# A three-layer block: a new head, convolution pieces spaced three to four gate jobs, and a layer norm folded and moved behind the pooled jobs

## The chip, the cores and the metric

One core of a Trainium2 chip runs the whole program in one launch. The metric is the device time of one execution in microseconds (us), as the median of several runs. TensorE (PE) multiplies, ScalarE (ACT), VectorE (DVE) and GpSimd (POOL) work on elements, and SyncE (SP) issues the transfers from HBM.

## The reference

For 256 tokens of width 1024 in float32, a first block is computed (three mixers side by side: attention over selected tokens, attention over compressed, selected and windowed keys, and a state-space mixer; then a feed-forward net with a squared ReLU), then a second block of two layers and a final norm. The parts that the change touches:

```python
def rmsnorm(x, g):                      # head of both blocks, final norm
    return x * lax.rsqrt(jnp.mean(x * x, -1, keepdims=True) + EPS_RMS) * g

def even_mixer(h, ...):                 # first layer of the second block
    a_val, a_glu, a_gate, b_val, b_gate = jnp.split(h @ w_in, 5, axis=-1)
    u = a_val * sigmoid(a_glu)
    u = causal_depthwise_conv(u, conv_w, conv_b)        # 31 taps
    u = silu(layernorm(u, ln_g, ln_b))                  # over 1024 channels
    ya = u * silu(a_gate)
    d = multiscale_pool_diff(b_val)                     # windows 2, 4, 8, 16
    yb = (group_matmul(d, pool_w) + pool_b) * pool_scale * silu(b_gate)
    return concatenate([ya, yb]) @ w_out
```

## The kernel before

Activations lie channel by token: a chunk is 128 channels by 256 tokens, x is eight chunks. A job is one output chunk of a projection, named by its projection and number: (job, b_gate, 7). It multiplies 128 by 128 weight blocks with the input's chunks, eight blocks to a unit of 512 KB. SP streams 286 units through a ring of five slots; a slot is refilled once PE has used it. Exactness needs two parts of each number: for a unit, ACT rounds it into ring_hi (L901, three slots), and DVE or POOL (on_gpsimd says which) subtracts that from the unit, in place (L567, the remainder). Input chunks are rounded the same way by a step "split" (ACT, L922 or L924) and its remainder (DVE or POOL, L575; or "lo" on DVE, L1124). A block is then three matmuls (L1770 to L1772). The projections in PLAIN (b_val, pool) run in plain float32 (L1757). Job results go to three PSUM slots in turn; a job starts when the job three before it has been read.

schedule() writes one list of steps by hand. Every engine walks this list in order and executes its part of each step, so an engine's queue is the list's order, and semaphores join the engines. Rounding a unit (wsplit) is put in front of the first job of the unit two before it.

The head: SP loads the parameters, x, then units. "spin" is a row of matmuls without use. nsq squares a chunk of x (DVE), nsum adds its mean on PE, norm takes the root (ACT) and the reciprocal (DVE). The first eight jobs (HEAD: iq 0, iq 1, ik, dk, kc, vc, ks, kw) multiply x before it is normed; "scale" multiplies their results by the reciprocal on DVE, and ACT copies them. hf writes the normed chunks. "halves" prepares scaled parameters (seven small DVE instructions, L1094 to L1103). ksq squares the keys (L1211), PE sums them (L1557), cmp_in adds positions to the compression's input (four DVE instructions each, L1203), and cmp_mm multiplies it (64 small matmuls, L1548).

The even layer: 48 jobs in the order val_glu and b_val, a_gate, b_gate, pool. The convolution is 32 pieces (econv), each four taps of two chunks on DVE (L1414), the sum in PSUM; before, one piece follows each job from the sixth on. A gate job is read by ACT (tanh, L1022) and DVE (L1470). lnm adds the convolved chunks' mean on PE (L1712), lns subtracts it (L1425), lsq squares (L1428), lnv sums the squares on PE (L1720), takes root, reciprocal (L1431) and multiplies by it (L1433), lnout makes ya: scale and shift on ACT (L935), tanh (L939), two DVE instructions (L1437, L1439). Pooled jobs are read by ACT (L980) and DVE (L1476). Then even_yb (eight jobs over yb) and even_ya (eight over ya) add to x (L1499).

The tail: odd_out's eight jobs add to x, a last norm, eight hf instructions (L1115), four stores.

Of the kernel before, what the change touches and what calls it, by code (L numbers as in the profile page):

```python
# [11 lines left out]
P = 128  # L12
S = 256
# [57 lines left out]
HF_ROUND = {0: 0, 2: 1, 3: 2, 4: 3}  # L71
# [19 lines left out]
def schedule():  # L91
# [132 lines left out]
    for n, job in enumerate(order):  # L224
        if job == pool[0]:
            out += [("lnm", 6), ("lnm", 7)]
# [70 lines left out]
    out += [("nsum", 4, 7), ("norm", 4)] + [("hf", 4, c) for c in range(8)] + [("store",)]  # L297
# [7 lines left out]
    for u in range(units):  # L305
        if starts[8 * u][1] not in PLAIN:
            splits.setdefault(("nsq", 0, 4) if u < AHEAD else starts[8 * (u - AHEAD)], []).append(("wsplit", u))
# [51 lines left out]
def program(nc, x_t, w_stream, w_tok, w_cmp, w_rgi, cols, rows, out):  # L359
# [24 lines left out]
    with ExitStack() as ctx:  # L384
# [61 lines left out]
        half = sb("half", [P, 172])  # L446
# [151 lines left out]
        def _(sp_eng):  # L598
            sp_eng.dma_start(par[:, :], cols).then_inc(sem("par_in"), 16)
            for c in range(0, 8, 2):  # L600
                sp_eng.dma_start(arena[:, XT + c:XT + c + 2, :], x_t[:, c:c + 2, :]).then_inc(sem(f"x_in{c}"), 16)
            for u in range(n_units):
                if u == RING:
# [9 lines left out]
            for c in range(0, 8, 2):  # L613
                sp_eng.wait_ge(sem("hf_ready"), 8 * HF_ROUND[4] + c + 2)
# [130 lines left out]
        def _(act):  # L745
# [27 lines left out]
            for s in steps:  # L773
# [152 lines left out]
                elif k == "ynorm":  # L926
                    ps = take(s)
                    act.activation(root[:, 0, :], ps, ACT.Sqrt, bias=small[:, 3:4], scale=0.5).then_inc(read["mean", "A"], 1); note(read["mean", "A"])
                elif k == "lnv":
                    ps = take(s)  # L930
                    act.activation(root[:, 0, :], ps, ACT.Sqrt, bias=small[:, 1:2]).then_inc(read["mean", "A"], 1); note(read["mean", "A"])
                elif k == "lnout":
                    c = s[1]
                    act.wait_ge(sem("ln_z"), c + 1)
                    link(act.activation(A(AC + c), A(AC + c), ACT.Identity, bias=half[:, 8 + c:9 + c],  # L935
                                        scale=half[:, c:c + 1]))
                    if c >= 4:
                        act.wait_ge(sem("yaf_ready"), c - 3)
                    act.activation(ln_gate(c), A(AC + c), ACT.Tanh).then_inc(sem("ln_tanh"), 1); note(sem("ln_tanh"))  # L939
# [12 lines left out]
                elif k == "ffsq":  # L952
# [4 lines left out]
                    act.activation(A(FFS + j % 4), A(FFR + j % 4), ACT.Square).then_inc(sem("ffs_ready"), 1); note(sem("ffs_ready"))  # L957
                elif k == "rgi":
# [67 lines left out]
        def _(dve):  # L1026
# [55 lines left out]
            for s in steps:  # L1082
                k = s[0]
                if k not in ("nsq", "lo", "hf"):
# [7 lines left out]
                elif k == "halves":  # L1092
                    dve.wait_ge(sem("par_in"), 16)
                    link(dve.tensor_scalar(half[:, 0:16], par[:, AT["ln_g"]:AT["ln_g"] + 16], 0.5, None, ALU.mult))  # L1094
# [13 lines left out]
                elif k == "hf":  # L1108
                    _, q, c = s
                    if c == 0 and q < 4:  # L1110
# [3 lines left out]
                    g = {0: "norm1", 2: "even_g", 3: "odd_g", 4: "final_g"}[q]  # L1114
                    dve.scalar_tensor_tensor(out=A((HF0 if q == 0 else HF) + c), in0=A(XT + c), scalar=col(g, c),  # L1115
                                             in1=rin, op0=ALU.mult, op1=ALU.mult)\
                        .then_inc(sem("hf_ready"), 1); note(sem("hf_ready"))
                elif k == "lo":
# [303 lines left out]
                elif k == "lns":  # L1422
                    c = s[1]
                    done = read["mean", "D"] if c == 7 else sem("dve_chain")
                    dve.tensor_tensor(A(AC + c), A(AC + c), take(("ln",)), ALU.subtract).then_inc(done, 1); note(done)  # L1425
                elif k == "lsq":
                    c = s[1]
                    dve.tensor_tensor(A(SQ + c), A(AC + c), A(AC + c), ALU.mult).then_inc(sem("lsq_ready"), 1); note(sem("lsq_ready"))  # L1428
                elif k == "lnv":
                    was_read(dve, s)  # L1430
                    link(dve.reciprocal(rin, root[:, 0, :]))  # L1431
                    for c in range(8):
                        dve.tensor_tensor(A(AC + c), A(AC + c), rin, ALU.mult).then_inc(sem("ln_z"), 1); note(sem("ln_z"))  # L1433
                elif k == "lnout":
                    c = s[1]
                    dve.wait_ge(sem("ln_tanh"), c + 1)
                    link(dve.scalar_tensor_tensor(out=ln_gate(c), in0=ln_gate(c), scalar=1.0, in1=A(AC + c),  # L1437
                                                  op0=ALU.add, op1=ALU.mult))
                    dve.scalar_tensor_tensor(out=A(SQ + c), in0=ln_gate(c), scalar=0.5, in1=A(GA + c),  # L1439
                                             op0=ALU.mult, op1=ALU.mult)\  # L1440
# [63 lines left out]
        def _(pe):  # L1504
            pe.wait_ge(sem("zeros"), SMALL_ZEROS)
            seen = set()
            for s in steps:
# [4 lines left out]
                elif k == "nsum":  # L1512
# [5 lines left out]
                    pe.wait_ge(sem("sq_ready"), 8 * q + c + 1)  # L1518
# [336 lines left out]
```

## Time and profile before

| | |
|---|---|
| median of three runs | 1109.18 us (1108.31 to 1110.3) |
| the profiled execution | 1108.1 us, span of its instructions 1106.4 us |
| mean granted clock of TensorE | 0.988 |
| PE busy | 1055.5 us, 95% |
| DVE, ACT, POOL busy | 711.0, 591.1, 603.0 us |
| HBM read | 155.65 MB, 142 GB/s over the span |

The profile is one execution, taken by the hardware profiler. Its page lists busy time by engine and the costliest groups of instructions by line of the kernel; the other views are answers to questions about the same trace: who waited for whom, instructions in order of time, and busy time in given stretches. Matmuls are pipelined, so the time of one is longer than the distance of two.

### The profile page before, as it was taken

The numbers are of one execution on the slowest core, as the hardware profiler recorded it, in microseconds if no ns is written. First come the engines' busy times: TensorE is split into PE (matmuls) and PEld (weight loads), VectorE is DVE, ScalarE is ACT, GpSimd is POOL, SyncE is SP. The second block draws the span as 40 slices with busy tenths as digits, with TensorE's granted clock in tenths as the row PEclk, the third lists the DMA queues.
The fourth block names the chain that finished last, engine by engine and source line by source line (L and its number), as shares of the span: only waits on it lengthen the run. The fifth ranks groups of instructions, "written<-read, shape, count | busy, mean of one in ns | idle before, by whom it ended". The sixth has DMA issues, their size and how long they took to land. (4 is left out here: it accounts for less than half of the span.)

```text
span 1106.4 us, 21405 instructions
## 1 busy us (share of the span) xinstructions
PE 1055.5 (95%) x8189; PEld 989.5 (89%) x8189; DVE 711.0 (64%) x1494; ACT 591.1 (53%) x1177; POOL 603.0 (55%) x457
## 2 busy tenths in 40 slices
PE   8989999999999999999999999999898989999996
PEld 7789888898889998989999999999898979899986
DVE  8759587566663326685485553334799985688964
ACT  4435666766665447763445564434324446468731
POOL 3536444544454459644534444346678757567951
PEclk9989999999999999999999999999999999999999
DMA  8224333233223442225555555555444534544442
GB/s 302 95 82 149 121 112 111 97 127 115 102 96 122 146 138 99 89 96 169 176 170 174 189 178 185 173 181 177 138 170 144 166 131 148 195 135 153 152 137 73
DMA packets 43158, 158.08 MB, mean 143 GB/s; under 512 B 4913, under 2 KB 4913, under 8 KB 42673
## 3 DMA queue, kind: packets, MB, share of 16 engines
q1 hardware_dynamic: 42912, 156.69, 42.5%
q8 instruction: 65, 1.06, 0.4%
q14 instruction: 37, 0.29, 0.1%
q10 hardware_dynamic: 144, 0.03, 0.0%
HBM read 155.65 MB, written 1.05 MB: 142 GB/s over the span
## 5 line engine op out<-in xcount | busy, mean ns | idle before, releaser
L1770 PE MATMUL p_proj<-arena_r,ring_hi 128*128 128x256 f32 x2208 | 658.8, 298 | 21.4 <-POOL ring_lo L567 7.2
L1771 PE MATMUL p_proj<-arena_r,ring_hi 128*128 128x256 f32 x2208 | 626.9, 284 | 0.0
L1772 PE MATMUL p_proj<-arena_r,ring_lo 128*128 128x256 f32 x2208 | 626.4, 284 | 0.0
L567 POOL TENSOR_TENSOR ring_lo<-ring,ring_hi 128x1024 fp32r<-128x1024 f32 x182 | 436.7, 2401 | 298.7 <-ACT ring_hi L901 297.8
L1770 PEld LDWEIGHTS p_proj<-arena_r,ring_hi 128*128 128x128 f32 x2208 | 424.9, 192 | 41.5 <-issue 22.3
L1771 PEld LDWEIGHTS p_proj<-arena_r,ring_hi 128*128 128x128 f32 x2208 | 425.5, 193 | 8.0 <-issue 6.0
L1772 PEld LDWEIGHTS p_proj<-arena_r,ring_lo 128*128 128x128 f32 x2208 | 425.2, 193 | 0.0
L901 ACT ACTIVATE ring_hi<-ring 128x1024 fp32r<-128x1024 f32 x276 | 290.5, 1053 | 114.5 <-PE p_proj L1772 112.8
L567 DVE TENSOR_TENSOR ring_lo<-ring,ring_hi 128x1024 fp32r<-128x1024 f32 x94 | 118.8, 1264 | 70.5 <-ACT ring_hi L901 69.3
L675 POOL TENSOR_TENSOR sbuf_s<-sbuf_s,srow 128x256 f32<-128x256 f32 (+1 forms) x48 | 42.8, 892 | 83.5 <-DVE srow L1325 58.9
L924 ACT ACTIVATE arena_r<-arena 128x256 fp32r<-128x256 f32 x108 | 42.5, 408 | 44.5 <-DVE arena L1492 22.3
L575 POOL TENSOR_TENSOR arena_r<-arena,arena_r 128x256 fp32r<-128x256 f32 x64 | 51.4, 816 | 18.1 <-ACT arena_r L924 18.0
L1499 DVE TENSOR_TENSOR arena<-arena,p_proj 128x256 f32<-128x256 f32 x40 | 16.8, 421 | 63.8 <-PE p_proj L1772 63.5
L922 ACT ACTIVATE arena_r<-arena,par 128x256 fp32r<-128x256 f32 x48 | 23.7, 505 | 63.9 <-DVE arena L1499 47.6
L1313 DVE CUSTOM_DVE_ANT_0 sbuf_s<-p_score,caus,nrq 128x128 f32<-128x128 f32 (+1 forms) x64 | 24.2, 415 | 41.3 <-PE p_score L1610 39.3
L1022 ACT ACTIVATE th<-p_proj 128x256 f32<-128x256 f32 x44 | 16.8, 383 | 61.1 <-PE p_proj L1772 61.1
L1414 DVE SCALAR_TENSOR_TENSOR p_score<-arena,par,p_score 128x256 f32<-128x256 f32 x116 | 47.0, 482 | 1.2
L847 ACT ACTIVATE sbuf_s<-sbuf_s,srow 128x128 f32<-128x128 f32 (+1 forms) x96 | 42.6, 450 | 3.1 <-DVE srow L1313 3.1
L1757 PE MATMUL p_proj<-arena,ring 128*128 128x256 f32 x160 | 36.9, 381 | 3.8 <-ACT p_proj L980 2.0
L1757 PEld LDWEIGHTS p_proj<-arena,ring 128*128 128x128 f32 x160 | 29.6, 190 | 8.9 <-ACT p_proj L980 3.2
L1138 DVE SCALAR_TENSOR_TENSOR arena<-p_proj,rinv 128x256 f32<-128x256 f32 x32 | 13.6, 424 | 37.2 <-PE p_proj L1772 37.2
L575 DVE TENSOR_TENSOR arena_r<-arena,arena_r 128x256 fp32r<-128x256 f32 x44 | 27.1, 615 | 15.3 <-ACT arena_r L924 13.8
(279 smaller groups left out, 1194.9 us busy)
## 6 DMA issues: line engine op xcount, KB each, us to landing
ring<-w_stream SPq DMA_DIRECT2D x286, 512.0 KB, 3.3
arena<-w_tok SPq DMA_DIRECT2D x1, 1632.0 KB, 13.1
arena<-w_rgi SPq DMA_DIRECT2D x1, 1536.0 KB, 6.3
arena<-x_t SPq DMA_DIRECT2D x4, 256.0 KB, 4.8
arena<-w_cmp SPq DMA_DIRECT2D x1, 1024.0 KB, 16.3
out_t<-arena SPq DMA_DIRECT2D x4, 256.0 KB, 2.4
par<-cols SPq DMA_DIRECT2D x1, 323.0 KB, 3.1
row<-rows ACTq DMA_DIRECT2D x1, 32.0 KB, 3.3
```

What stands on the lines that cost most here:

```text
L567: return eng.tensor_tensor(ring_lo[:, u % RING, :, :].rearrange("p k n -> p (k n)"), ring[:, u % RING, :, :].rearrange("p k n -> p (k n)") ...
L575: return eng.tensor_tensor(lo(c), src(c), hi(c).bitcast(F32), ALU.subtract)
L675: pool.tensor_tensor(p, p, r.unsqueeze(2).to_broadcast([P, 2, kl]), ALU.mult)\
L847: ins = act.activation(p, p, ACT.Exp, bias=srow[:, i % 4, 2 + h:3 + h], scale=-1.0, accum_out=srow[:, i % 4, 4 + h:5 + h])
L901: act.activation(ring_hi[:, hi_slot[u], :, :].rearrange("p k n -> p (k n)"), ring[:, u % RING, :, :].rearrange("p k n -> p (k n)"), ACT.Copy)\
L924: ins = act.activation(hi(c), src(c), ACT.Copy)
L1313: ins = dve.tensor_tensor_reduce(out=x[:, h, :], in0=ps[:, h, :], in1=mask[:, t, 0:kl], scale=nrq[:, n:n + 1], scalar=-MARK, op0=ALU.add, ...
L1414: ins = dve.scalar_tensor_tensor(out=A(AC + cc) if tap == CONV_K - 1 else acc, in0=ub[:, cc, tap:tap + S], scalar=col("even_cw", CONV_K * ...
L1757: mm = pe.matmul(slot(s)[:, 0:S], ring[:, u % RING, b % 8, :], rhs[c], start=(c == 0), stop=(c == n - 1))
L1770: pe.matmul(slot(s)[:, 0:S], w_hi, hi, start=(c == 0), stop=False)
L1771: pe.matmul(slot(s)[:, 0:S], w_hi, lo, start=False, stop=False)
L1772: mm = pe.matmul(slot(s)[:, 0:S], w_lo, hi, start=False, stop=(c == n - 1))
```

## The change

In the head, SP loads unit 0 ahead of x; all eight x chunks are split first, with halves ahead of them; squares of chunks 4 to 7 go to ACT (nsqa); all eight nsum steps follow iq 1; the first 22 spins become 20 in one row; remainders of iq's two units change engines. In the even layer, econv follows each job until val_glu 15, then three of four gate jobs, and the last piece follows pool 1. The last two lnm, all lns and lsq go behind even_yb 0; lsq is done by ACT; lnv goes behind even_yb 2, and lnout interleaves with even_yb 3 to 7. The factor of the layer norm is folded: lnv multiplies by half[c] = ln_g/4 and the reciprocal at once, ACT's tanh takes scale 2 and shift ln_b/2, and DVE adds ln_b/4 in its last instruction; ACT's scale and shift go. In the tail, ACT multiplies x by the final gain (xg), and four DVE instructions of two chunks (hfin) multiply by the reciprocal.

```diff
@@ schedule()
-    out += [("spin", 12), ("fills", 0)]
+    out += [("spin", 20), ("fills", 0), ("units", 0), ("halves",)]
     for c in range(8):
-        if c < 4:
-            out += [("nsq", 0, c), ("split", "h0u", c), ("nsum", 0, c), ("lo", "h0u", c)]
-        else:
-            out += [("split", "h0u", c), ("lo", "h0u", c)]
-    out += [("spin", 10)] + [("nsq", 0, c) for c in range(4, 8)]
+        out += [("split", "h0u", c), ("lo", "h0u", c)]
+    out += [("units", 1)] + [("nsq", 0, c) for c in range(4)] + [("nsqa", c) for c in range(4, 8)]
     for n, job in enumerate(HEAD):
         out.append(job)
-        if n == 0:
-            out += [("nsum", 0, c) for c in range(4, 8)] + [("norm", 0)]
-        else:
+        if n == 1:
+            out += [("nsum", 0, c) for c in range(8)] + [("norm", 0)]
+        if n >= 1:
             out.append(("scale", HEAD[n - 1]))
...
-    out += [("scale", HEAD[7]), ("halves",)]
+    out += [("scale", HEAD[7])]
...
-        if job == pool[0]:
-            out += [("lnm", 6), ("lnm", 7)]
...
-        if n >= 5 and conv < 32:
+        if n >= 5 and (n < 24 or n < 40 and n % 4 < 3) or job == pool[1]:
             out.append(("econv", conv))
             conv += 1
-            if conv in (10, 18, 26):
+            if conv in (11, 19, 27):
                 out += [("lnm", conv // 8 * 2 - 2), ("lnm", conv // 8 * 2 - 1)]
...
-            out.append(("lns", job[2]))
-            if job[2] >= 1:
-                out.append(("lsq", job[2] - 1))
             if job[2] >= 2:
                 out.append(("split", "yb", job[2] - 2))
-    out += [("lsq", 7), ("split", "yb", 6), ("split", "yb", 7)]
+    out += [("split", "yb", 6), ("split", "yb", 7)]
     assert conv == 32
-    out += [even_yb[0], ("lnv",)] + even_yb[1:4]
+    out += [even_yb[0], ("lnm", 6), ("lnm", 7)] + [("lns", c) for c in range(8)] + [("lsq", c) for c in range(8)]
+    out += even_yb[1:3] + [("lnv",)]
     for c in range(8):
-        out += ([even_yb[4 + c // 2]] if c % 2 == 0 else []) + [("lnout", c)]
-        if c >= 3:
-            out.append(("split", "ya", c - 3))
-    out += [("split", "ya", c) for c in range(5, 8)]
+        out += ([even_yb[3 + c // 2]] if c % 2 == 0 else []) + [("lnout", c)]
+        if c >= 2:
+            out.append(("split", "ya", c - 2))
+    out += [("split", "ya", 6), even_yb[7], ("split", "ya", 7)]
...
-    out += [("nsum", 4, 7), ("norm", 4)] + [("hf", 4, c) for c in range(8)] + [("store",)]
+    out += [("nsum", 4, 7), ("norm", 4)] + [("xg", c) for c in range(8)] + [("hfin", c) for c in range(0, 8, 2)]
@@ on_gpsimd(u)
+            if unit_of[u] == "iq":
+                return hi_turn[u] == 1
@@ SP
-            for c in range(0, 8, 2):
-                sp_eng.dma_start(arena[:, XT + c:XT + c + 2, :], x_t[:, c:c + 2, :]).then_inc(sem(f"x_in{c}"), 16)
             for u in range(n_units):
+                if u == 1:
+                    for c in range(0, 8, 2):
+                        sp_eng.dma_start(arena[:, XT + c:XT + c + 2, :], x_t[:, c:c + 2, :]).then_inc(sem(f"x_in{c}"), 16)
@@ ACT
+                elif k == "lsq":
+                    act.wait_ge(sem("lsub"), c + 1)
+                    act.activation(A(SQ + c), A(AC + c), ACT.Square).then_inc(sem("lsq_ready"), 1)
...
-                    link(act.activation(A(AC + c), A(AC + c), ACT.Identity, bias=half[:, 8 + c:9 + c],
-                                        scale=half[:, c:c + 1]))
                     if c >= 4:
                         act.wait_ge(sem("yaf_ready"), c - 3)
-                    act.activation(ln_gate(c), A(AC + c), ACT.Tanh).then_inc(sem("ln_tanh"), 1)
+                    act.activation(ln_gate(c), A(AC + c), ACT.Tanh, bias=half[:, 8 + c:9 + c], scale=2.0)
...
+                elif k == "xg":
+                    was_read(act, ("job", "odd_out", c), "D")
+                    act.activation(A(HH + c), A(XT + c), ACT.Identity, scale=col("final_g", c))
@@ DVE
+                elif k == "hfin":
+                    dve.wait_ge(sem("xg_ready"), c + 2)
+                    dve.tensor_tensor(A(HF + c, 2), A(HH + c, 2), rin.unsqueeze(1).to_broadcast([P, 2, S]), ALU.mult)
...
-                        dve.tensor_tensor(A(AC + c), A(AC + c), rin, ALU.mult)
+                        dve.scalar_tensor_tensor(out=A(AC + c), in0=A(AC + c), scalar=half[:, c:c + 1], in1=rin,
+                                                 op0=ALU.mult, op1=ALU.mult)
...
-                    link(dve.scalar_tensor_tensor(out=ln_gate(c), in0=ln_gate(c), scalar=1.0, in1=A(AC + c), ...
-                    dve.scalar_tensor_tensor(out=A(SQ + c), in0=ln_gate(c), scalar=0.5, in1=A(GA + c), ...
+                    link(dve.scalar_tensor_tensor(out=ln_gate(c), in0=ln_gate(c), scalar=1.0, in1=A(GA + c), ...
+                    dve.scalar_tensor_tensor(out=A(SQ + c), in0=A(AC + c), scalar=half[:, 172 + c:173 + c],
+                                             in1=ln_gate(c), op0=ALU.add, op1=ALU.mult)
```

## Rows read from the trace of the kernel before

**Rows 1.** The page: busy us, share, instructions; a group: busy, mean ns.

```profile
PE 1055.5 (95%) x8189; PEld 989.5 (89%) x8189; DVE 711.0 (64%) x1494; ACT 591.1 (53%) x1177; POOL 603.0 (55%) x457
...
L567 DVE TENSOR_TENSOR ring_lo<-ring,ring_hi 128x1024 fp32r<-128x1024 f32 x94 | 118.8, 1264 | 70.5 <-ACT ring_hi L901 69.3
```

**Rows 2.** Who PE waited for, 0 to 66 us: total, times, longest.

```profile
PE p_score L1548 <- DVE arena L1203: 2.4, 1, 2.4
...
PE p_pv L1557 <- DVE th L1211: 1.0, 1, 1.0
```

**Rows 3.** Stretches of 2 us: length, busy by engine, granted clock, DMA.

```profile
56.00:58.00 2.00, 1.02 (x10) 1.05 (x11) 1.94 (x4) 0.00 (x0) 0.00 (x0) 0.71 0.60 234
...
66.00:68.00 2.00, 2.00 (x14) 2.00 (x14) 0.00 (x0) 0.00 (x0) 2.00 (x1) 0.73 0.00 0
...
910.00:912.00 2.00, 2.00 (x12) 2.00 (x12) 1.84 (x5) 0.51 (x2) 1.44 (x2) 0.55 0.82 258
```

**Rows 4.** Timeline of the head: start, us, engine, instruction, idle time before.

```profile
12.37 1.06 ACT L901 ACTIVATE ring_hi<-ring 128x1024 fp32r<-128x1024 f32 x1 [0.20 <-DMA ring<-w_stream]
...
16.59 1.89 PE L1519 MATMUL p_mean<-arena,mean_d 128*128 128x256 f32 x8
...
18.51 0.47 ACT L781 ACTIVATE root<-p_mean,small 128x256 f32<-128x256 f32 x1 [3.79 <-PE p_mean L1519]
```

**Rows 5.** Timeline of DVE, POOL and PE, 39 to 57 us.

```profile
39.20 0.58 DVE L1094 TENSOR_SCALAR half<-par 128x16 f32<-128x16 f32 x1
...
44.60 0.88 DVE L1211 TENSOR_TENSOR th<-arena 128x256 f32<-128x256 f32 x2
45.52 2.94 DVE L1203 TENSOR_TENSOR arena<-arena,par 64x120 f32<-64x120 f32 x8
45.62 5.64 PE L1530 MATMUL p_score<-arena 128*128 128x408 f32 x16
...
51.75 5.08 DVE L1203 TENSOR_TENSOR arena<-arena,par 64x120 f32<-64x120 f32 x8
53.23 2.37 POOL L567 TENSOR_TENSOR ring_lo<-ring,ring_hi 128x1024 fp32r<-128x1024 f32 x1 [9.14 <-ACT ring_hi L901]
```

**Rows 6.** Who PE waited for, 850 to 900 us.

```profile
PE p_proj L1770 <- ACT th L1022: 2.7, 4, 0.7
PE p_mean L1712 <- DVE arena L1414: 1.2, 1, 1.2
```

**Rows 7.** Timeline of DVE, gates of a_gate 0 and behind the convolution.

```profile
850.14 0.42 DVE L1470 SCALAR_TENSOR_TENSOR arena<-th,p_proj 128x256 f32<-128x256 f32 x1 [1.45 <-ACT th L1022]
...
898.14 0.88 DVE L1470 SCALAR_TENSOR_TENSOR arena<-th,p_proj 128x256 f32<-128x256 f32 x2
```

**Rows 8.** Timeline of ACT: tanh of a_gate 0, 1, b_gate 7; lnout 0.

```profile
849.64 0.38 ACT L1022 ACTIVATE th<-p_proj 128x256 f32<-128x256 f32 x1 [3.71 <-PE p_proj L1772]
...
852.52 0.38 ACT L1022 ACTIVATE th<-p_proj 128x256 f32<-128x256 f32 x1 [1.55 <-PE p_proj L1772]
...
898.68 0.38 ACT L1022 ACTIVATE th<-p_proj 128x256 f32<-128x256 f32 x1 [3.41 <-PE p_proj L1772]
...
927.60 0.59 ACT L935 ACTIVATE arena<-arena,half 128x256 f32<-128x256 f32 x1
```

**Rows 9.** Timeline of DVE: even_yb 0's addition, lnv, even_ya 0's addition.

```profile
914.55 0.42 DVE L1499 TENSOR_TENSOR arena<-arena,p_proj 128x256 f32<-128x256 f32 x1 [0.50 <-PE p_proj L1772]
918.54 1.76 DVE L1431 RECIPROCAL p_mean<-root 128x256 f32<-128x256 f32 x1 [3.57 <-ACT root L931]
920.34 2.74 DVE L1433 TENSOR_TENSOR arena<-arena,p_mean 128x256 f32<-128x256 f32 x8
...
946.05 0.42 DVE L1499 TENSOR_TENSOR arena<-arena,p_proj 128x256 f32<-128x256 f32 x1 [1.37 <-PE p_proj L1772]
```

**Rows 10.** Who PE waited for, 915 to 948 us.

```profile
PE p_proj L1770 <- POOL arena_r L575: 3.5, 2, 2.4
```

**Rows 11.** Timeline of DVE in the tail.

```profile
1100.29 3.22 DVE L1115 SCALAR_TENSOR_TENSOR arena<-arena,par,p_mean 128x256 f32<-128x256 f32 x8
```

More of the change, by code:

```diff
@@ L306, in schedule @@
         if starts[8 * u][1] not in PLAIN:
-            splits.setdefault(("nsq", 0, 4) if u < AHEAD else starts[8 * (u - AHEAD)], []).append(("wsplit", u))
+            splits.setdefault(("units", u) if u < AHEAD else starts[8 * (u - AHEAD)], []).append(("wsplit", u))
     final = []
@@ L445, in program @@
         dec = sb("dec", [P, 32])
-        half = sb("half", [P, 172])
+        half = sb("half", [P, 180])
         m8 = sb("m8", [P, 8])
@@ L928, in _ @@
                     act.activation(root[:, 0, :], ps, ACT.Sqrt, bias=small[:, 3:4], scale=0.5).then_inc(read["mean", "A"], 1); note(read["mean", "A"])
+                elif k == "lsq":
+                    c = s[1]
+                    act.wait_ge(sem("lsub"), c + 1)
+                    act.activation(A(SQ + c), A(AC + c), ACT.Square).then_inc(sem("lsq_ready"), 1); note(sem("lsq_ready"))
                 elif k == "lnv":
@@ L934, in _ @@
                     act.wait_ge(sem("ln_z"), c + 1)
-                    link(act.activation(A(AC + c), A(AC + c), ACT.Identity, bias=half[:, 8 + c:9 + c],
-                                        scale=half[:, c:c + 1]))
                     if c >= 4:
                         act.wait_ge(sem("yaf_ready"), c - 3)
-                    act.activation(ln_gate(c), A(AC + c), ACT.Tanh).then_inc(sem("ln_tanh"), 1); note(sem("ln_tanh"))
+                    act.activation(ln_gate(c), A(AC + c), ACT.Tanh, bias=half[:, 8 + c:9 + c], scale=2.0)\
+                        .then_inc(sem("ln_tanh"), 1); note(sem("ln_tanh"))
                 elif k == "uroot":
@@ L957, in _ @@
                     act.activation(A(FFS + j % 4), A(FFR + j % 4), ACT.Square).then_inc(sem("ffs_ready"), 1); note(sem("ffs_ready"))
+                elif k == "nsqa":
+                    c = s[1]
+                    act.wait_ge(sem(f"x_in{c - c % 2}"), 16)
+                    act.activation(A(HF0 + c), A(XT + c), ACT.Square).then_inc(sem("sqa_ready"), 1); note(sem("sqa_ready"))
+                elif k == "xg":
+                    c = s[1]
+                    was_read(act, ("job", "odd_out", c), "D")
+                    act.activation(A(HH + c), A(XT + c), ACT.Identity, scale=col("final_g", c))\
+                        .then_inc(sem("xg_ready"), 1); note(sem("xg_ready"))
                 elif k == "rgi":
@@ L1083, in _ @@
                 k = s[0]
-                if k not in ("nsq", "lo", "hf"):
+                if k not in ("nsq", "lo", "hf", "hfin"):
                     settle()
@@ L1093, in _ @@
                     dve.wait_ge(sem("par_in"), 16)
-                    link(dve.tensor_scalar(half[:, 0:16], par[:, AT["ln_g"]:AT["ln_g"] + 16], 0.5, None, ALU.mult))
+                    link(dve.tensor_scalar(half[:, 0:8], par[:, AT["ln_g"]:AT["ln_g"] + 8], 0.25, None, ALU.mult))
+                    link(dve.tensor_scalar(half[:, 8:16], par[:, AT["ln_g"] + 8:AT["ln_g"] + 16], 0.5, None, ALU.mult))
+                    link(dve.tensor_scalar(half[:, 172:180], par[:, AT["ln_g"] + 8:AT["ln_g"] + 16], 0.25, None,
+                                           ALU.mult))
                     link(dve.tensor_scalar(half[:, 16:40], par[:, AT["b_rg"]:AT["b_rg"] + 24], 0.5, None, ALU.mult))
@@ L1109, in _ @@
                     _, q, c = s
-                    if c == 0 and q < 4:
+                    if c == 0:
                         link(dve.tensor_scalar(rin, rinv[:, :], 1.0, None, ALU.mult))
@@ L1423, in _ @@
                     c = s[1]
[L1424 to L1428, printed above, removed]
+                    dve.tensor_tensor(A(AC + c), A(AC + c), take(("ln",)), ALU.subtract)\
+                        .then_inc(sem("lsub"), 1); note(sem("lsub"))
+                    if c == 7:
+                        settle()
+                        dve.nop().then_inc(read["mean", "D"], 1); note(read["mean", "D"])
                 elif k == "lnv":
@@ L1436, in _ @@
                     dve.wait_ge(sem("ln_tanh"), c + 1)
-                    link(dve.scalar_tensor_tensor(out=ln_gate(c), in0=ln_gate(c), scalar=1.0, in1=A(AC + c),
+                    link(dve.scalar_tensor_tensor(out=ln_gate(c), in0=ln_gate(c), scalar=1.0, in1=A(GA + c),
                                                   op0=ALU.add, op1=ALU.mult))
-                    dve.scalar_tensor_tensor(out=A(SQ + c), in0=ln_gate(c), scalar=0.5, in1=A(GA + c),
-                                             op0=ALU.mult, op1=ALU.mult)\
+                    dve.scalar_tensor_tensor(out=A(SQ + c), in0=A(AC + c), scalar=half[:, 172 + c:173 + c],
+                                             in1=ln_gate(c), op0=ALU.add, op1=ALU.mult)\
                         .then_inc(sem("yaf_ready"), 1); note(sem("yaf_ready"))
@@ L1517, in _ @@
                         readers_done(pe, key)
-                    pe.wait_ge(sem("sq_ready"), 8 * q + c + 1)
+                    if q == 0 and c >= 4:
+                        pe.wait_ge(sem("sqa_ready"), c - 3)
+                    else:
+                        pe.wait_ge(sem("sq_ready"), (8 * q - 4 if q else 0) + c + 1)
                     mm = pe.matmul(slot(key), mean_d[:, :], A((HF0 if q == 0 else HF) + c),
```

11 lines of the change are left out of this document (7 added, 4 removed).

## Prediction

> **What bounds the kernel now.** The first view is the page's busy table: TensorE (PE) is busy for 95% of the span, 50.9 us short of it [rows 1]. So the kernel is a queue of matmuls, and a change is worth what it takes out of, or puts into, those 50.9 us, and what it does to the clock. I read next who PE waits for, stage by stage, then the timeline of the other engines just ahead of each wait, and last the granted clock.
>
> In the head PE waits 2.4 us for the compression input (DVE L1203) and 1.0 us for the key squares (DVE L1211) [rows 2]. The larger cost is behind the 2.4: the clock falls to 0.50 from about 56.9 to 67.1, and the compression matmuls and the next job run through that at half speed [rows 3]. At half speed 10.2 us hold 5.1 us of work, so 5.1 us are lost there.
>
> In the even layer VectorE sets the pace. A gate job is 24 matmuls, 2.88 us from one tanh to the next [rows 8]; VectorE needs 48.0 for thirteen gates with a convolution piece each, 3.7 per job [rows 7]. PE waits for it: 2.7 us through the tanh's buffers, 1.2 at the mean [rows 6]. From tanh of a_gate 0 to that of b_gate 7 are 49.0 us where 15 jobs need 43.2 and the mean's matmuls 1.0. Afterwards PE waits for the last pieces of ya (3.5 us) [rows 10]; even_ya 0 is added at 946.05 [rows 9].
>
> In the tail nothing overlaps: a reciprocal (1.76 in rows 9), eight multiplications in 3.22 us, stores [rows 11].
>
> **The head.** SP issues unit 0 ahead of x. The same bytes then stand in front of unit 1, so unit 1 lands when it did: ScalarE (ACT) got it at 12.37 [rows 4]. Rounding 1.06 and a VectorE remainder 1.26 [rows 1] (on GpSimd (POOL) it would be 2.4) let iq 1 start at 14.75, however early iq 0 ran. iq 1 takes 2.88, to 17.6. All eight sums now follow it: four took 1.89 (1.6 until the next matmul is taken) [rows 4], eight about 3.3, so ik starts at 20.9, as before (18.1 plus 2.88). Gain so far: nothing, and the square root moves from 18.51 to about 21.2, 2.7 later. Behind it on ACT are the copies that free the three PSUM slots and the rounding of unit 4 and on, and behind that rounding POOL's remainders. PE will wait a few tenths in front of dk, kc, vc and kw. Bounds 0 (the old slack covers it) and 2.7 (all of it); each unit's rounding and remainder is a chain nearly as long as a job, so I take +2.0. The four squares on ACT (nsqa) lie beside iq 1: nothing, as the sums come later than they.
>
> "halves" leaves 39.20 to 44.60 on VectorE [rows 5] and runs at about 5.3 beside the wait for x. Its two added instructions and the shorter list cost at most 2 us there, hidden by unit 1's landing. The key squares then start right behind kw: the wait of 1.0 goes. VectorE does not gain the whole 5.4 us: the first eight compression additions took 2.94 us while POOL was idle, the second eight 5.08 us with a POOL remainder (53.23, 2.37) inside them [rows 5], so one addition stood still while POOL worked. The squares and the first additions now fall beside POOL's remainders of units 8 and 9 and the last h0 pieces, until some 46.6, and one VectorE instruction passes per POOL instruction. I work it as six in that stretch and four after it (1.5): 48.1; the reciprocal and two multiplications 2.8, a square 0.45: 51.3; the second eight 2.94: 54.2. POOL's next remainder starts 1.97 after the end of the second token projection, as now (51.26 to 53.23 [rows 5]), and that projection is over at 52.3 (2.0 later in kw, 1.0 of wait gone): 54.3. It is a close thing. If they pass, PE (dq 0 until 55.3) does not wait: -2.4. If one is caught they end at some 57 and PE waits 1.1 to 1.5.
>
> The Trainium skill ("SBUF — State Buffer", section "Who interferes with whom") has the rule behind these rows: a Vector instruction with two SBUF inputs and a GpSimd one that reads SBUF exclude each other for a whole instruction. The trace agrees (2.94 against 5.08), and it speaks against this move, since the work taken forward lands in POOL's busiest stretch; without it the additions would be done by 51, the sum would be the same -11.3, and nothing in it would be close.
>
> With the idle stretch gone the clock should not fall in front of the compression. But those 64 matmuls of 30 columns did not bring it back up either [rows 3], so a shorter fall behind them is likely. Of 5.1 us lost I take half back, 2.5; bounds 0 and 5.1. Head: +2.0 - 1.0 - 2.4 - 2.5 = -3.9, between +3 (nothing given back, one new fall of the clock) and -8.5 (no lateness, all of the clock).
>
> **The even layer.** Up to val_glu 15 nothing moves but the mean's step by one job, in front of a PE wait. From a_gate 0 three jobs of four carry a piece, so VectorE needs 3 x 3.7 + 0.46 = 11.6 per four jobs and PE 11.5: balanced. PE: 849.6 + 15 x 2.88 + 1.0 = b_gate 7 done at 893.8, 4.9 earlier than 898.7 [rows 8]. VectorE: 13 gates and 13 pieces took 48.0 (850.14 to 898.14) [rows 7]; without the short last piece (2.6) and with three more gates (0.46) it is 46.7, so b_gate 7's gate is done at 896.9, within the three slots: no wait.
>
> Pooled jobs: two start at once, the third needs b_gate 7's slot (896.9). The last piece (2.6) comes behind pool 1 on VectorE, 897.8 to 900.4, and the read-outs of pools 2 to 7 wait behind it, so pool 5 starts at 901 and pool 7 ends at 903.7. The layer norm's sixteen VectorE instructions are no longer between the read-outs. Last yb: read-out 904.9, rounding 905.7, and POOL, which has a unit's remainder and the yb pieces queued (0.8 each), 907.3. even_yb 0 ends at 907.7, against 914.5 [rows 9]. Then, new on PE's path, the mean's last 1.1 (before: ahead of the pools): 908.8. VectorE subtracts the mean eight times (0.46 each) to 912.5, ACT squares behind it (0.41 each) to 913. In front of that wait on ACT nothing is lost; behind it are the roundings of units 237 and 238, 1.05 each, needed at 918 and 921, ready at 916.4 and 919. PE covers it with even_yb 1 and 2 (to 914.5), then the variance, 3.45 as now: 918.0. Root 0.47, reciprocal 1.76, eight multiplications at 0.42 (0.34 now: they gain a factor): 923.7.
>
> The tail of the norm is shorter: ACT's scale step (0.59) and its hand-over go, only the tanh stays, and it follows even_yb 3 where it followed even_yb 4 at 927.6, 4.5 us after the normed chunks were ready at 923.1 [rows 8, 9]. VectorE needs 0.95 per chunk as now. Eight of them from 924.2, with four additions and a ring remainder (1.26) between, end at 934.3; the last rounding follows unit 243's on ACT, 935.3. On POOL that unit's remainder (2.4) stands ahead of the last piece: 938.0. even_ya 0 (from 932.9) ends at 938.4 against 946.0: -7.6. Two gaps of 1.2 and 1.4 us among the pooled jobs may bring the fall of the clock at 910 back [rows 3] (two windows near 0.55, cost up to 1.7; today's 914.5 holds it): I take half, so -6.7. Bounds: -2.5 if the sequence of the norm must be waited out as now and only the conv's balance is kept, -8.5 with all clock kept.
>
> **The tail.** ACT multiplies x by the final gain behind the root (eight of 0.42, two ahead of each addition), beside the reciprocal. Four multiplications of 512 columns take over from eight of 256 (0.40) [rows 11]. One of 512 lies between 0.61 (0.34 of rows 9 plus 256 further columns at about 0.27, an estimate) and 0.81: 2.45 to 3.2 for 3.22; I take -0.7, bounds 0 and -0.8.
>
> **Sum.** -3.9 - 6.7 - 0.7 = -11.3. The profiled execution took 1108.1 (span 1106.4 plus 1.7), 1.1 below the median of 1109.18; against the median that is 1097.9, said as 1098.0.
>
> **Rivals.**
> A, the forecast: 1098.0, own range 1095.5 to 1101. Chance 0.52.
> B, the head gives nothing back: an addition is caught by POOL, the clock falls there as now, and PE's idle time between iq 0 and iq 1 (1 to 2 us, new) may bring a fall of its own. Head +2.0 - 1.0 + 1.5 = +2.5: 1109.2 + 2.5 - 6.7 - 0.7 = 1104.3. For: 48.1 above is within tenths of its limit. Against: even when caught, the wait is shorter than 2.4. Chance 0.25.
> C, all of the clock comes back: head +2.0 - 1.0 - 2.4 - 5.1 = -6.5, even layer -7.6, tail -0.8: 1094.3. For: PE is busy right up to the compression. Against: its few columns. Chance 0.14.
> D, slower: the layer norm's chain is the bound of the even layer, and moving its start behind the pools delays its end. From the last piece (898.1) to even_ya 0's end (946.05) are 47.9 us. The last piece now ends at 900.4, so with the same length even_ya 0 ends 2.3 later; head +1.0 with the addition caught as now, tail -0.7: 1111.8. For: PE does wait at that end for ya today [rows 10]. Against: 4.5 us of that chain are only its place behind even_yb 4, and VectorE's squares leave it. It decides once the chain from the mean to the last piece of ya, 29 us as I work it, passes 37 us. Chance 0.06.
> The rest (0.03): the parts cancel within the limit of what can be told, 0.2%, 2.2 us either way.
>
> **Numbers.** Range 1093 to 1105: it holds A, B and most of C and leaves out D. Faster by over 0.2% (below 1107.0): A, B and C, 0.91; within: 0.03; slower: D, 0.06.
>
> **What would show it.** iq 1 starts at 14 to 15 and ik near 21; the square root near 21; key squares right behind kw; PE's wait on L1203 gone and the clock 1.00 in front of the compression (a wait there and 0.50: B). tanh of b_gate 7 near 894 after 15 steps of 2.88; last conv piece behind pool 1; even_yb 0 added near 908, even_ya 0 some 30 us later. The last result some 0.7 us sooner after the reciprocal. I am wrong if PE waits between a_gate 3 and b_gate 7, or if even_ya 0 waits for ya by more than 3 us.

## The result and the profile after

The changed kernel takes 1104.8 us (median of 7 runs, 1101.75 to 1106.42) where the kernel before takes 1109.2 in the same series: a ratio of 0.9950, interval 0.9936 to 0.9964, or 4 to 7 us faster. The forecast was 11 us, 1098. In a second series it took 1104.0, ratio 0.9950 (0.9925 to 0.9975).

The profiled execution is the fastest of its series, 1101.75 us with a span of 1100.0. PE's total on the page answers to [rows 1]:

```profile
PE 1053.6 (96%) x8185; PEld 988.9 (90%) x8185; DVE 704.8 (64%) x1480; ACT 594.5 (54%) x1189; POOL 602.6 (55%) x457
```

PE is 46.4 us short of the span, where it was 50.9. Who PE waited for from 0 to 70 us (total, times, longest), against [rows 2]:

```profile
...
PE p_score L1568 <- DVE arena L1219: 1.7, 1, 1.7
PE p_proj L1790 <- DVE arena_r L1140: 1.3, 1, 1.3
PE p_proj L1790 <- ACT arena L991: 0.9, 2, 0.4
PE p_proj L1790 <- POOL ring_lo L562: 0.8, 2, 0.5
PE p_proj L1790 <- DVE ring_lo L562: 0.6, 1, 0.6
```

The key squares' wait is gone. That for the compression (L1568 is the old L1548) is still there, 1.7 for 2.4. Three small waits are new; the last in the list, for DVE's ring remainder, was 1.6 before. Their source is on the timelines of DVE, PE and ACT in the head (start, length; against [rows 4]):

```profile
7.09 2.27 DVE L1109 TENSOR_SCALAR par<-par 128x24 f32<-128x24 f32 x1
...
10.06 4.13 DVE L1140 SCALAR_TENSOR_TENSOR arena_r<-arena,par,arena_r 128x256 fp32r<-128x256 f32 x8
14.22 1.22 DVE L562 TENSOR_TENSOR ring_lo<-ring,ring_hi 128x1024 fp32r<-128x1024 f32 x1
15.48 3.63 DVE L1099 TENSOR_TENSOR arena<-arena 128x256 f32<-128x256 f32 x4
...
18.48 3.61 PE L1539 MATMUL p_mean<-arena,mean_d 128*128 128x256 f32 x16
...
22.13 0.47 ACT L777 ACTIVATE root<-p_mean,small 128x256 f32<-128x256 f32 x1 [6.12 <-PE p_mean L1539]
```

The reader is to see a queue. One instruction of halves (L1109) stands 2.27 us beside POOL's remainder of unit 0 (6.96 to 9.32); so the remainders of h0u start at 10.06, unit 1's at 14.22 (ACT had rounded that unit by 12.3), and iq 1 at 15.50. The four squares take 3.63 beside POOL's next remainder, the root comes at 22.13 instead of 18.51.

The compression's additions on DVE, and POOL beside them, answer to [rows 5]:

```profile
44.39 5.63 DVE L1219 TENSOR_TENSOR arena<-arena,par 64x120 f32<-64x120 f32 x8
...
53.31 4.96 DVE L1219 TENSOR_TENSOR arena<-arena,par 64x120 f32<-64x120 f32 x8
...
44.04 2.53 POOL L562 TENSOR_TENSOR ring_lo<-ring,ring_hi 128x1024 fp32r<-128x1024 f32 x1
46.53 1.49 POOL L570 TENSOR_TENSOR arena_r<-arena,arena_r 128x256 fp32r<-128x256 f32 x2
55.39 2.38 POOL L562 TENSOR_TENSOR ring_lo<-ring,ring_hi 128x1024 fp32r<-128x1024 f32 x1 [7.37 <-ACT ring_hi L897]
```

Both eights are caught by a remainder; alone they take 2.94. The second eight end at 58.27, PE has been free since 56.7.

In the even layer the tanh of a_gate 0 and b_gate 7 (against [rows 8]) lie 44.05 us apart where it was 49.04. even_yb 0 and even_ya 0 are added 8.6 and 7.8 us sooner than in [rows 9], of which 2.7 were there already at a_gate 0. ACT first, then DVE:

```profile
846.96 0.39 ACT L1030 ACTIVATE th<-p_proj 128x256 f32<-128x256 f32 x1 [6.03 <-PE p_proj L1792]
...
891.01 0.38 ACT L1030 ACTIVATE th<-p_proj 128x256 f32<-128x256 f32 x1 [2.50 <-PE p_proj L1792]
...
905.97 0.42 DVE L1516 TENSOR_TENSOR arena<-arena,p_proj 128x256 f32<-128x256 f32 x1 [3.24 <-PE p_proj L1792]
...
938.21 0.42 DVE L1516 TENSOR_TENSOR arena<-arena,p_proj 128x256 f32<-128x256 f32 x1 [1.37 <-PE p_proj L1792]
```

PE's waits from 890 to 970 us, against [rows 6, 10]: those among the gates are gone, and there is one of 3.6 us in front of even_ya 0.

```profile
PE p_proj L1790 <- POOL arena_r L570: 3.6, 1, 3.6
PE p_proj L1777 <- issue: 3.3, 2, 2.0
PE p_proj L1790 <- POOL ring_lo L562: 0.7, 1, 0.7
```

Behind that wait, and behind one of 1.89 us in front of a_gate 0, the clock is at its lower level, 1.2 GHz (stretches of 2 us; busy time and instructions of PE, PEld, DVE, ACT, POOL; granted clock, DMA share, GB/s); in the profile before neither place shows it (other executions of the old layer do, see the part on the even layer below):

```profile
844.00:846.00 2.00, 2.00 (x11) 2.00 (x11) 0.82 (x3) 0.00 (x0) 2.00 (x2) 0.50 0.00 0
940.00:942.00 2.00, 2.00 (x11) 2.00 (x11) 0.00 (x0) 0.12 (x1) 1.80 (x1) 0.50 0.91 367
```

### The profile page after: what moved, and what is told of

It is laid out like the page before. It is cut to its first block, busy times and chain, and to the rows that moved or that the text cites. A ratio compares the mean times of both kernels' runs of the same rounds, so it can differ in the third digit from the quotient of the medians.

```text
span 1100.0 us, 21397 instructions
## 1 busy us (share of the span) xinstructions
PE 1053.6 (96%) x8185; PEld 988.9 (90%) x8185; DVE 704.8 (64%) x1480; ACT 594.5 (54%) x1189; POOL 602.6 (55%) x457
## 4 chain that ended last, share of the span: by engine, by line
PE 74%; DVE 14%; ACT 5%; POOL 3%; issue 3%; DVEq 0%; ACTq 0%; POOLq 0%
PE p_proj L1790 20%; PE p_proj L1791 19%; PE p_proj L1792 19%; PE p_score L1630 3%; PE p_proj L1777 2%; PE p_pv L1658 2%; POOL ring_lo L562 2%; PE p_mean L1539 2%; PE p_turn L1640 1%; ACT ring_hi L897 1%; POOL arena_r L570 1%; DVE ring_lo L562 1%; DVE arena L1359 1%; PE p_score L1698 1%; DVE arena L1219 1%
```

## The experiments

Each was timed in five rounds beside runs of the kernel before. The change was cut into its parts (e), put beside variants of itself (f, g), and tried with one edit from outside it (h). Intervals of the ratio are some 0.10 to 0.25% to either side, so times within 2 to 3 us of each other are told apart by the traces only. No run takes the moved norm without the spacing, or the folded factor, alone.

**e1_head** is the kernel before with the first hunks of the diff (head, SP, on_gpsimd) and nothing else.

> The kernel before with the head of the change alone (unit 0 ahead of x, halves and the splits first, eight sums behind iq 1). Theory P, read from the two traces: the head only moves its waits about (kw 3.4 us later, the key squares' wait gone, 1.7 instead of 2.4 us in front of the compression) and its gain is the half-speed stretch of 10.2 us alone, 5.1 us: kernel 3 us faster, 1106. Theory Q, the sum of the prediction: 3.9 us faster, 1105.3. Rival R, the head gives nothing back and what was gained lies in the other parts: within 1 us of 1109. P and Q are told apart by the trace (start of ik near 22.5 or 21; PE's wait in front of the compression there or gone), R by the time.

Measured: 1109.26 against 1109.38, ratio 0.9999 (0.9989 to 1.0010). Rival R: the head alone gives nothing, although its profiled execution passes dq 1 at 64.52 us instead of 68.45 (dq 0 and dq 1 are the first two jobs behind HEAD, and the compression stands between them). The wait in front of the compression is 1.7 us, as in the changed kernel.

**e2_even** is the kernel before with the hunks of the even layer alone.

> The kernel before with the even layer of the change alone (pieces three per four gate jobs, layer norm behind the pooled jobs and folded). Theory P: its path is some 7.8 us shorter up to even_ya 0, but PE waits about 3.6 us there for the last piece of ya, and the idle stretches of PE ahead of the gates and there bring the clock down for 3.4 us each, so that 3 us are left: 1106. Theory Q: the part alone gives the predicted 6.7, and it is the head in front of it that shifts where the clock falls: 1102.5. In both tanh of b_gate 7 comes after 15 steps of 2.88 and even_yb 0 ends 8 us earlier than before.

Measured: 1103.99, ratio 0.9953 (0.9939 to 0.9967), 5.2 us faster. Between P and Q, and nearly all of what the whole change gives.

**e3_spacing** takes only the places of the pieces, the layer norm stays where it was:

```diff
-        if n >= 5 and conv < 32:
+        if n >= 5 and (n < 24 or n < 40 and n % 4 < 3) or n == 39:
```

> The kernel before with nothing changed but the places of the convolution's pieces: one behind each job to val_glu 15, then three of four gate jobs, the last behind b_gate 7; layer norm as before. Theory P (the norm's chain from the last piece to even_ya 0 decides; it was 47.9 us and starts when the last piece is done): the gates run 4.9 us sooner but the last piece comes no sooner than before (898 to 899), so even_ya 0 moves by less than 1.5 us: 1108 to 1109. Theory Q (the place of the pieces is the gain, 4.9 us of PE's waits among the gates): 1104.5.

Measured: 1111.82, ratio 1.002 (1.001 to 1.003): slower than either expectation. PE's waits from 850 to 950 us:

```profile
PE p_mean L1712 <- DVE arena L1414: 6.0, 1, 6.0
PE p_proj L1770 <- POOL arena_r L575: 4.3, 4, 2.5
...
```

What PE gains among the gates it waits for at the mean, now in one piece, and 894.8 to 901.6 behind it run at half clock. The last piece is done at 898.0, as before, and even_ya 0 ends 49.2 us later, where it was 47.8. So spacing alone gives nothing here; with the norm moved and folded (e2) the layer gains 5.2.

**e4_tail** is the kernel before with xg and hfin alone.

> The kernel before with the tail of the change alone (gain on ACT behind the root, four multiplications of 512 columns). The prediction had 0.7 us faster (four at 0.61 to 0.81 in place of eight in 3.22); from the two traces it is 0.4 us: 1108.8. A rival: a 512-column multiplication with one factor broadcast goes at the full rate of two SBUF reads and takes 0.81 or more, or each waits for ACT's gains, and nothing is left: 1109.2. The time is at the limit of what can be told, so the trace's tail decides.

Measured: 1110.14, ratio 1.0007 (0.9996 to 1.0018): nothing that can be told. Its trace shows four multiplications in 2.48 us for 3.22 [rows 11], but from the last addition to the end of the span it is 9.7 us where it was 10.1: behind the multiplications 3.2 us pass instead of 2.9.

**f0_after** is the changed kernel again.

> The changed kernel once more, beside the three that follow, for a closer median and a second profile. Both theories: 1104 to 1105. Where its clock falls is open: theory P (the falls of 3.4 us belong to idle stretches of PE, and which of them meet one differs from execution to execution) expects falls at other idle stretches than 119.8, 488.8, 840.4, 933.9 and 1052.8, and other ones spared; the rival (each idle stretch of a given length always costs the same) expects the same five.

Measured: 1104.0. The falls of the clock behind the five idle stretches of the expectation are there again, some 4 us later, and one more, and that is the one that matters. The stretch from 60 to 62 us in the first profile of this kernel:

```profile
60.00:62.00 2.00, 2.00 (x38) 2.00 (x37) 1.92 (x5) 0.00 (x0) 0.00 (x0) 1.00 0.03 8
```

and in the second, whose wait in front of the compression is the same 1.69 us:

```profile
60.00:62.00 2.00, 2.00 (x22) 2.00 (x21) 1.92 (x5) 0.00 (x0) 0.00 (x0) 0.50 0.03 8
66.00:68.00 2.00, 2.00 (x11) 2.00 (x11) 0.00 (x0) 0.51 (x1) 1.42 (x1) 0.50 0.00 0
```

22 matmuls in the time of 38. dq 1 ends at 69.90 us there and at 65.37 in the first: 4.5 us by the execution, not by the program. Between these two profiles theory P holds for this wait alone. The other traces bear it out for the rest: f3 meets the same idle stretches of 1.8 us at 118.1 and 1.66 at 486.8 without a fall, f4 one of 3.2 in front of even_ya 0 without a fall, and the kernel before stays at 1.00 behind its 1.93 us in front of a_gate 0, where e1 and e4, with the same old layer, fall.

**f2_sums_split** changes the head's order:

```diff
-    out += [("spin", 20), ("fills", 0), ("units", 0), ("halves",)]
+    out += [("spin", 20), ("fills", 0), ("units", 0)]
...
+        if n == 0:
+            out += [("nsum", 0, c) for c in range(4, 8)]
         if n == 1:
-            out += [("nsum", 0, c) for c in range(8)] + [("norm", 0)]
+            out += [("nsum", 0, c) for c in range(4)] + [("halves",), ("norm", 0)]
```

> The changed kernel, with halves moved behind the squares and sums on VectorE's queue, and the sums of chunks 4 to 7 (squared by ACT) in front of iq 1, those of 0 to 3 behind it. Theory P (the head's loss is the late norm: root 22.1 where it was 18.5, and kw 3.4 us late by it): the remainders of h0u start near 8 instead of 10, iq 1 near 14, the root comes at 19 to 20, kw ends 2 to 3 us sooner than in the changed kernel, and that stays: 1102. Rival (what PE gains before the compression it waits for there, since the additions stand beside POOL's remainders whenever they come, or the clock falls again behind the longer wait): the wait of 1.7 us in front of the compression grows by as much, 1104.5.

Measured: 1102.82, ratio 0.9939 (0.9920 to 0.9959), 1.2 below f0_after, inside the intervals. The trace tells: the remainders of h0u start at 7.53, the root at 19.87, kw ends 1.8 us sooner, and the wait in front of the compression stays 1.7, so the rival's longer wait did not come. The clock did fall behind it in this profile, to 0.50 from 59.1 to 65.9, so the time does not decide between the two. The first instruction of halves again stands beside POOL, and the reciprocal waits for halves until 20.88 (DVE):

```profile
16.87 2.23 DVE L1104 TENSOR_SCALAR half<-par 128x8 f32<-128x8 f32 x1
19.13 0.17 DVE L1105 TENSOR_SCALAR half<-par 128x8 f32<-128x8 f32 x1
...
20.00 0.18 DVE L1111 TENSOR_SCALAR par<-par 128x24 f32<-128x24 f32 x1
```

**f3_cmp_later** moves the compression behind dq 1:

```diff
-    keys = {0: [("cmp_mm",)], 1: [("qsq", 2)],
+    keys = {1: [("cmp_mm",), ("qsq", 2)],
```

> The changed kernel with the compression one job later, behind dq 1 in place of dq 0. Theory P (the additions that POOL catches cost PE its wait of 1.7 us and in some executions a fall of the clock behind it): no wait there, 1.7 us less and up to 5 in the executions in which the clock fell: 1102 to 1103. Rival (the 64 small matmuls of the compression bring the clock down wherever they stand, or the later compression is waited for by the selection): no gain, 1104.5 or more.

Measured: 1101.44, ratio 0.9925 (0.9900 to 0.9950), 2.6 below f0_after; the two intervals overlap, so the trace tells. PE's waits from 0 to 70 us no longer have one for the compression, and the clock is 1.00 from 6.5 to 412.7 us:

```profile
...
PE p_proj L1790 <- DVE arena_r L1140: 1.5, 1, 1.5
PE p_proj L1790 <- ACT arena L991: 0.9, 2, 0.4
PE p_proj L1790 <- POOL ring_lo L562: 0.8, 2, 0.5
PE p_proj L1790 <- DVE ring_lo L562: 0.6, 1, 0.6
```

The 64 small matmuls by themselves don't bring the clock down in this execution.

**h0_before_cmp** makes this edit in the kernel before, **h1_head_cmp** in e1_head.

> The kernel before with one edit that is no part of the change: the compression one job later, behind dq 1 (as in f3). Theory P (PE's wait for the additions, 2.4 us, and the half-speed stretch behind it are what the old head loses there): both go, 2.4 and up to 5 us: 1103 to 1105. Rival (the small matmuls bring the clock down by themselves; or the additions end past dq 1): 1108 or more.

> The kernel before with the new head, which alone gave nothing, and the compression one job later. Theory P (the new head's gain was held back by the wait that was left in front of the compression, 1.7 us, and by the fall of the clock behind it in some executions): 3 us faster than the head alone, 1106, but no faster than the old head with the same edit, since kw is 3.4 us late in the new one: 1 to 3 us slower than h0. Rival (the new head is the better one once the wait is gone): 1 to 3 us faster than h0.

Measured: h0 1104.19, ratio 0.9971 (0.9956 to 0.9986); h1 1105.17, ratio 0.9966 (0.9951 to 0.9981). Both are clear of the noise: h0 against the kernel before, h1 against e1_head (0.9999, 0.9989 to 1.0010), 3 to 4 us faster by one line in either head. h0 is in theory P's range, though not all of the wait went:

```profile
PE p_score L1548 <- DVE arena L1203: 0.7, 1, 0.7
```

Behind it the clock is at half from 59.5 to 66.3 in the profiled execution. h1 has no wait there and no fall before 118. h1 against h0 is within 3 us either way, so the expectations for that pair are not decided, and no gain of the new head can be told with this line in both.

**f4_lnv_sooner** moves the variance one job forward:

```diff
-    out += even_yb[1:3] + [("lnv",)]
+    out += [even_yb[1], ("lnv",), even_yb[2]]
```

> The changed kernel with lnv, the variance of the layer norm, behind even_yb 1 instead of even_yb 2. Theory P (the chain from the mean to the last piece of ya sets even_ya 0, as its 3.6 us of waiting show, and 1.5 to 2 of the clock's fall behind that wait go with it): root near 913.5 instead of 916, the last piece of ya 2.5 us sooner, PE's wait in front of even_ya 0 about 1: 1101 to 1102. Rival (ACT's roundings of units 238 and 239 come behind the root, POOL's remainders behind them, and PE waits for those among even_yb 3 to 7; or PE waits for the squares in front of the variance): the wait only changes its place, 1104.5.

Measured: 1105.59, ratio 0.9961 (0.9945 to 0.9977), no gain. PE's waits from 900 to 970 us:

```profile
PE p_proj L1790 <- POOL arena_r L570: 3.2, 1, 3.2
PE p_proj L1790 <- DVE arena_r L1140: 2.5, 1, 2.5
PE p_mean L1740 <- DVEq L1444: 1.0, 1, 1.0
```

The root comes 1.8 us sooner, but the pieces of ya stand in the list behind the additions of even_yb 4 to 6, which PE paces: the last is done at 932.6, as before. Behind the 3.2 in front of even_ya 0 the clock stays at 1.00 in this execution, and falls behind the 2.5 instead. The rival holds in its last clause (PE waits in front of the variance); the wait of 2.5 us, in front of a remainder of h3u at 963, is new and its cause was not followed.

**g2_ya7** puts the last rounding of ya ahead of that of unit 243:

```diff
-    out += [("split", "ya", 6), even_yb[7], ("split", "ya", 7)]
+    out += [("split", "ya", 6), ("split", "ya", 7), even_yb[7]]
```

> The changed kernel with the rounding of the last piece of ya ahead of that of unit 243, so that POOL takes the piece's remainder before the unit's. Theory P (PE's wait of 3.6 us in front of even_ya 0 is POOL's 2.35 for the unit, and the piece's remainder slowed beside VectorE's ring remainder, 1.70 for 0.74): the wait shrinks to about 0.5, the fall of the clock behind it goes: 3 to 4.5 us faster than the changed kernel, 1100. Rival (unit 243 is late then, and PE waits for it in front of even_ya 1): the wait is cut in two, 1103.

Measured: 1105.28, ratio 0.9971 (0.9957 to 0.9985): no better than the changed kernel. PE's waits from 915 to 965 us:

```profile
PE p_proj L1790 <- POOL ring_lo L562: 2.7, 2, 2.0
PE p_proj L1790 <- POOL arena_r L570: 0.4, 1, 0.4
```

The rival: even_ya 0 ends 3.2 us sooner than in f0_after (which has the same falls of the clock up to there), then PE waits 2.0 for unit 243 and the clock falls there as before; at even_ya 7 0.9 is left.

**g3_all** has the edits of f2, f3 and g2 together.

> The changed kernel with three edits together: f2's order of halves and sums, f3's later compression, g2's last piece of ya. If each acts by itself as seen or expected (1.2, 2.6, 3 to 4 us): 1097 to 1098. Rival (one wait covers another, or the clock falls at the next idle stretch instead): 1100.

Measured: 1098.91 against 1108.35, ratio 0.9912 (0.9898 to 0.9926): 9.8 us faster than the kernel before, between the two expectations, and the fastest version here. In its profile the clock is 1.00 up to 120 us and nothing waits for the compression; the wait for unit 243 (2.0) and the falls at a_gate 0 and even_ya are still there, and one among the pools is new.

## Why the prediction was wrong

Direction and range held, the size did not: the head was to give 3.9 us and gives nothing. Two steps of its sum failed, each by nearly 2 us: the wait for the compression, which was to go and stayed at 1.7 us (-0.7 for -2.4), and the late norm, which came through whole (+3.9 for +2.0). The even layer fell short by a further 1.4, the tail by 0.3.

What came is the case of rival B, the head that gives nothing back: an addition is caught by POOL, and the clock falls behind the wait in some executions. That its 1104.3 is so near to 1104.8 is luck: its head was +2.5 and its even layer -6.7, where the stages below have -0.3 and -5.3. These stages and the tail's -0.4 make -6.0, inside the measured 4 to 7.

The single execution before was a poor measure, so I compare stages over several executions in which the stage's instructions are the same. Ends of jobs are the ends of their last matmuls, in us; kw is the last job of HEAD, ff2 7 the last one ahead of the even layer:

| stage | old code | new code | difference |
|---|---|---|---|
| end of kw | before, e2, e3, e4: mean 37.96 | after, f0, e1, f4, g2: mean 41.83 | +3.9 |
| end of dq 0 | the same: mean 53.79 | the same: mean 56.53 | +2.7 |
| end of dq 1 | 68.45, 67.46, 66.87, 66.28: mean 67.27 | 65.37, 69.90, 64.52, 65.28, 69.94: mean 67.00 | -0.3 |
| ff2 7 to even_ya 7 | before, e1, e4, h0, h1: 206.14, 210.29, 210.06, 207.66, 210.32: mean 208.89 | after, e2, f0, f2, f3: 203.57, 203.89, 203.50, 203.48, 203.47: mean 203.58 | -5.3 |

The two stages agree with the two kernels that have one part each (0 and -5.2).

**The head, +2.0 for the late norm: mis-sized, +3.9.** "Its two added instructions and the shorter list cost at most 2 us there, hidden by unit 1's landing" failed. halves lay in front of the h0u remainders, and unit 1's remainder behind these on the same engine; the queue, not the landing, set iq 1 (15.50, not 14.75) and the root (22.13, not 21.2, or 3.6 later than before). "I take +2.0" failed with it: I had expected slack behind the root to hide a part, and kw is late by all of it. f2 takes the queue apart, and 1.8 come back at kw; its time, 1.2 less, is inside the intervals.

**The head, -1.0 for the key squares: right.** kw is 3.9 later, dq 0 2.7.

**The head, -2.4 for the compression: this step failed.** "It is a close thing. If they pass, PE does not wait." They did not pass: I had the first eight end at 48.1 and they ended at 50.0, the second eight were to start at 51.3 and started at 53.31, and POOL's remainder at 55.39 caught one. The wait is 1.7 in all five executions with the new head, 2.4 in all four with the old, a gain of 0.7. What the wait costs with the falls behind it, h0 and h1 show: moving the compression takes 3 to 4 us out of either head.

**The head, -2.5 for the clock: right in the mean, but not in kind.** I had half the loss remain because a shorter fall behind the small matmuls seemed likely; the five executions with the new head have it at its full 10.2 us or not at all, so the agreement of the means is luck. The half-speed stretch behind the compression is there in all four executions with the old head, in two of five with the new one; what dq 1's -0.3 leaves for it after +2.7 and -0.7 is -2.3. In the profiled execution all of it is gone, so that profile alone would have shown the head 3.1 us faster, the other new one 1.5 slower. I had named the condition (a wait there and 0.50) but drawn it as one case or the other. Over all traces the clock fell behind the compression in four of four with a wait of 2.4, three of six with 1.7 (f2 is the third), in h0 with 0.7, and in none of the three without a wait (f3, h1, g3).

The Trainium skill ("TensorE: Matmul & The Clock Gate", section "Part 1: The HAM clock gate") says that what watches the engine runs on its own and does not start anew with a kernel, so that the slow phase at a kernel's start differs between runs. The two profiles of the changed kernel show a like difference in mid-kernel: 1.00 and 0.50 from 60 to 62 us behind the same 1.69 us. That it has the same cause is not shown.

**The even layer, -6.7: -5.3 in the mean, in part by luck.** The gates are right: 15 steps in 44.05 for the 44.2 worked out, and no wait of PE between a_gate 3 and b_gate 7. The norm's chain, the wait that I had wrong here, is 2.4 us worse than the walk: even_ya 0 gained 5.2 over a_gate 0, not 7.6. The last pair of DVE was done at 932.9, 1.3 later than the walk shifted by the 2.7 of a_gate 0, and POOL's last piece came behind unit 243's remainder as forecast, but beside DVE's ring remainder:

```profile
934.71 2.13 DVE L562 TENSOR_TENSOR ring_lo<-ring,ring_hi 128x1024 fp32r<-128x1024 f32 x1 [1.34 <-ACT ring_hi L897]
...
933.40 2.35 POOL L562 TENSOR_TENSOR ring_lo<-ring,ring_hi 128x1024 fp32r<-128x1024 f32 x1 [0.21 <-ACT ring_hi L897]
935.72 1.70 POOL L570 TENSOR_TENSOR arena_r<-arena,arena_r 128x256 fp32r<-128x256 f32 x1
```

1.70 for 0.74. So even_ya 0 waited 3.6, more than the 3 that I had named as a sign of error. The falls of the clock behind that wait and at a_gate 0 are in all five executions with the new layer. The fall that I feared among the pools is in none of these.

The old layer is not free of such falls; the one profile of the kernel before lacks these two. The clock falls at a_gate 0 in e1, e4, h0 and h1, and around even_ya 0 in e1, e4 and h1. In e1:

```profile
844.00:846.00 2.00, 2.00 (x12) 2.00 (x12) 0.09 (x1) 0.00 (x0) 2.00 (x2) 0.55 0.00 0
```

So the profile that I worked from was the fastest of five in this stage. Against it alone the new layer gains 2.6, and the rest of the 5.3 goes with falls that the sum did not know of.

**The tail, -0.7: the multiplications are right (2.48), the gain is not.** The trace gives 0.4 from the last addition to the end of the span, the time nothing that can be told. The sum left out what follows the multiplications, 3.2 us for 2.9; why it grew was not followed.

**Rival D (slower)** did not come. Half of its mechanism is borne out, that the norm's chain sets the layer's end: with the pieces moved and the norm left, e3 is 2.4 us slower. That moving the chain's start behind the pools delays its end is not: e2 is faster.

## What to carry to other kernels

A wait shortened but not removed keeps its risk: behind 1.7 us as behind 2.4 the clock fell, in three traces of six and four of four (too few for a rate), and a term that hangs on it should be taken over several executions of the same instructions, not from one profile. Before work is moved earlier on an engine, walk everything queued behind it, and look for the cheaper end of the wait: moving the waiting matmuls by one job, in one line, gave the old head as much, within 3 us, as all of the new one with the same line. Balancing one engine over a stage paid here only when the work that needs its end was moved along.

## What the runs showed of the hardware

A tensor_scalar of 8 or 24 columns, with one input in SBUF, took 2.23 and 2.27 us beside a POOL remainder and 0.17 to 0.18 beside none. I had counted only VectorE instructions with two inputs. The Trainium skill ("SBUF — State Buffer", section "Who interferes with whom") counts tensor_scalar among those that can take the port pair shared with GpSimd, under conditions on its operands; these rows agree.

The delay goes the other way too: POOL's remainder of one piece took 1.70 us instead of 0.74 beside VectorE's ring remainder.

The length of PE's idle stretch alone did not decide whether the granted clock fell to 0.50 behind it. It fell behind 1.65 us (at 488.8 in the changed kernel) and stayed at 1.00 behind 3.2 (at 933.9 in f4).
